# One block for the whole kernel, with the filter spectra made inside the hyena iterations

### What is the reference?

```python
p_x = (rmsnorm(x, norm_w[l]) * (1.0 + scale_x[:, None]) + shift_x[:, None]) @ w_in[l]
y_sx, _, _ = ssd_mixer(p_x[..., COL_XBC:COL_DT], p_x[..., COL_DT:COL_ZH], grid_row_conv, *ssd_p, hf_c, hb_c)
y_hx = hyena_mixer(p_x[..., COL_HY:], grid_row_conv, *hy_p)   # x0 * bidir_fft_conv(x1 * v, h_f, h_b, skip)
x = x + gate_x[:, None] * (merge_groups(p_x, y_sx, y_hx, gnorm_w[l]) @ w_out[l])
# the filters h_f, h_b: three sine layers over 2048 lags, h @ w4, times exp(-t * deltas)
# bidir_fft_conv: F = rfft(filt), U = rfft(u), y = irfft(U * F)[:L] + u * skip
```

### What does the change do?

The four blocks become one, with one set of PSUM banks and semaphores. In the opening, the squares of the tokens are summed on TensorE, and scaling and splitting go quarter by quarter between the first projections. The modulation products write four groups of 32 rows of one bank; the gate's products move into SSD iterations 2 to 5. The sine network stays in the opening. For the rest of the filters, each hyena iteration now makes the spectra of its own 128 channels, in three chunks of three lag slots, and keeps them on chip: the stored spectra, their indirect loads and their memory are gone. The token blocks are placed by a register instead. Filter and token transforms are both products of rounded parts, three passes each. The output part's squares, gating and weight loads are put between the last iteration's steps.

```diff
+            def rounded(out, table, high, low):
+                pe.matmul(out, fwd[:, 0, table], high, start=True, stop=False)
+                pe.matmul(out, fwd[:, 0, table], low, start=False, stop=False)
+                return pe.matmul(out, fwd[:, 1, table], high, start=False, stop=True)
...
+            def take_taps(ct, i):                       # PE; 3 chunks in each iteration
...
+                for m in range(CHUNK_SLOTS):
+                    for side in range(2):
+                        ins = pe.matmul(tr[:, side, m * P:(m + 1) * P], hT[rows, lags], w4[rows, m], start=True, stop=True)
...
+            def weigh_taps(ct, i):                      # DVE
+                done.start(dve.tensor_tensor(out, tr[:, :, 0:CHUNK_LAGS], win, ALU.mult), "taps_done")
...
+            def fold_taps(ct, i):                       # POOL
+                for part, op in enumerate((ALU.add, ALU.subtract)):
+                    add(sd[:, CHUNKS - 1 - i, part], src[:, 0], src[:, 1], "sd_done", op)
...
+            def round_taps(ct, i):                      # ACT
+                act.activation(sd_hi, sd[:, CHUNKS - 1 - i], ACT.Copy).then_inc(S["sd_hi"], 1)
...
+            def low_taps(ct, i):                        # POOL
+                add(sd_low[:, CHUNKS - 1 - i], sd[:, CHUNKS - 1 - i], sd_hi.bitcast(F32), "sd_low", ALU.subtract)
...
+            def transform_filter(ct, g):                # PE; 6 groups of 2 x 3 passes of 384 columns
+                pe.wait_ge(S["sd_low"], CHUNKS * ct + CHUNKS - chunk)
+                wait_pair(use)
+                for n, part in enumerate((half, 1 - half)):
+                    ins = rounded(pair(use)[:, n, 0:CHUNK_LAGS], 2 * half + n, sd_hi[:, part], sd_low[:, chunk, part])
...
-                for out, table, sd in zip(pair(use), (2 * odd, 2 * odd + 1), (odd, 1 - odd)):
-                    ins = pe.matmul(out, fwd[:, table], uT[:, sd, 4 * g:4 * g + 4].rearrange("p b c -> p (b c)"), start=True, stop=True)
+                for n, part in enumerate((half, 1 - half)):
+                    high, low = (u[:, part, 4 * blocks:4 * blocks + 4].rearrange("p b c -> p (b c)") for u in (u_hi, u_low))
+                    ins = rounded(pair(use)[:, n], 2 * half + n, high, low)
...
-            def load_spectra(ct):
-                rows = t["f_spec"].rearrange("c b p n -> (c b p) n")
-                for i in range(NB):
-                    at = bass.IndirectOffsetOnAxis(ap=ring[:, NB * ct + i:NB * ct + i + 1], axis=0)
-                    pool.indirect_dma_start(F[:, i].rearrange("p t c -> p (t c)"), None, rows, at).then_inc(S["f_in"], 16)
```

More of the change, by code:

```diff
@@ L88, in __call__, with packed @@
         return self.arena.buffer(at, [rows, *dims], dt)
+def packed(place, *shapes):
+    sizes = [int(np.prod(shape)) for shape in shapes]
+    whole = place(sum(sizes))
+    at, parts = 0, []
+    for shape, size in zip(shapes, sizes):
+        part = whole[:, at:at + size]
+        parts.append(part.rearrange("p (a b) -> p a b", b=shape[1]) if len(shape) == 2 else part)
+        at += size
+    return whole, parts
 class Signals:
@@ new lines, with program @@
+SCRATCH = {
+    "gate": [1, D],
+    "ys": [KT, P, OWN],
+    "yh": [KT, P, OWN],
+}
+def program(nc, t):
+    with ExitStack() as top:
+        arena = Arena(nc, top)
+        banks = top.enter_context(nc.psum_tensor("banks", [P, 8, BANK], F32))
+        pj, tr, st, ow, dft = banks[:, 0:2], banks[:, 2:4], banks[:, 4:6], banks[:, 6:8], banks[:, 4:8]
+        small = Carve(arena, 0, SMALL)
+        consts, (eye, sides, hy_taps, gn, hy_bias, expo) = packed(small, (P,), (2, NB), (3 * KT, 4), (2 * KT,), (KT,), (2 * SLOTS,))
+        places_row, mod, deltas = small(NB, rows=1, dt=U32), small(2, KT, 2), small(P)
+        x = Carve(arena, X_AT, REST_AT)
+        x_hi, x_lo, ctx = x(KT, SEQ, dt=F32R), x(KT, SEQ, dt=F32R), x(KT, CTX)
+        x_parts = (x_hi, x_lo)
+        x_hi_raw, x_raw = (Carve(arena, X_AT + n * X_WORDS, C_AT)(KT, SEQ) for n in range(2))
+        ada = [Carve(arena, X_AT + 2 * D * k, X_AT + X_WORDS)(2 * D) for k in range(KT)]
+        sums, btok = Carve(arena, REST_AT, W_RAW_AT)(TOK), Carve(arena, REST_AT, W_RAW_AT)(NCH, P)
+        w_raw = Carve(arena, W_RAW_AT, WORK_AT)(KT, P)
+        place = Carve(arena, WORK_AT, ARENA)
+        ssd_w = place(2, 2, KT, P, dt=F32R)
+        conv_at = place.at
@@ L649, in ssd @@
-        ys_out = keep["ys_out"]
-        block = ph.enter_context(nc.Block())
+        dtT = Carve(arena, scratch.at, scratch.at + TOK)(TOK)
+        ln_e, ln_s, ln_q, pos = (scratch(NCH, W2) for _ in range(4))
+        between = ln_q
+        w_dt_raw, w_dt = scratch(KT, W2), scratch(KT, 2 * W2, dt=F32R)
+        dt_consts, (strict, dt_bias, a_neg, pair_eye) = packed(scratch, (2, P), (W2,), (W2,), (W2,))
+        ones_sq = scratch(P)
+        net = Carve(arena, late, late + 2 * NCH * W2 + TOK)
@@ new lines, in program @@
+        feats, w1, w23, fb, turns = net(LAGS, rows=2 * EMB), net(P, rows=2 * EMB), net(2, P), net(4), net(CHUNKS, LAGS // 3)
+        freq = fb[:, 3:4]
+        stat = [place(2 * BANK) for _ in range(3)]
+        s_pad, ones = place(KT, W2), place(1)
+        c_pack, (c_cols, nw, ada_b) = packed(place, (KT, 2), (KT,), (2 * KT,))
+        adder, halves, means, roots = place(W2), place(NCH), place(NCH), place(NCH)
+        assert place.at <= HT_AT
+        gate_w, gate_sum = stat[0:2], stat[2]
+        gate_row = stat[0][0:1]
@@ L659, in ssd @@
         CTX_Q, OWN_Q = QUARTERS, QUARTERS + 1
-        TILES = [tile for pair in zip(WHOLE, OWN_TILES) for tile in pair]
-        FIRST = (0, CTX_Q, 1, 2, 3)
+        FIRST = (0, 1, 2, CTX_Q, 3)
+        IS_B = [tile >= T_B for tile in WHOLE]
+        XS = [k for k in range(N) if not IS_B[k]]
+        PARTS = (T_X1, T_V, T_X0, T_ZH)
+        X1, V, X0, ZH = range(4)
+        HY_TILES = [(ct - after_, part) for ct in range(KT + 1) for part, after_ in ((X1, 0), (X0, 1), (V, 0), (ZH, 1)) if 0 <= ct - after_ < KT]
@@ L666, in ssd @@
             JOBS += [(k, OWN_Q)]
+        JOBS += [(ct, part, q) for ct, part in HY_TILES for q in hy_quarters(part)]
         JOB = {job: n for n, job in enumerate(JOBS)}
-        IS_B = [tile >= T_B for tile in WHOLE]
-        XS = [k for k in range(N) if not IS_B[k]]
-        CONV = [job for job in JOBS if job[0] != "dt" and (job[1] != OWN_Q or IS_B[job[0]])]
-        GROUPS = ((16, 17, 0, 1), (2, 3, 4, 5), (6, 7, 8, 9), (10, 11, 12, 13), (14, 15))
-        FUSED = (1, 5, 7, 3, 4)
-        PARTS = (0, 1, 2, 5, 6, 7, 3, 4)
@@ L679, in normed_by, with last_job_of_tile, weights @@
-        def normed_by(q, k):
-            shared = [n for n in PARTS if n not in FUSED]
-            before = FIRST[:FIRST.index(q)]
-            return sum(KT if n == CTX_Q else len(shared) for n in before) + (k if q == CTX_Q else shared.index(k)) + 1
+        def last_job_of_tile(n):
+            if n < SSD_W:
+                return JOB[(n // 2, OWN_Q if n % 2 else 3)]
+            ct, part = HY_TILES[n - SSD_W]
+            return JOB[(ct, part, hy_quarters(part)[-1])]
+        def weights(n):
+            return ssd_w[:, n % 2] if n < SSD_W else h_w[:, n % 2]
@@ new lines, in _, with add @@
+            for q in FIRST[:2]:
+                take_roots(q)
+            pool.wait_ge(S["dt_hi"], 1)
+            done(pool.tensor_tensor(w_dt[:, :, W2:2 * W2], w_dt_raw, w_dt[:, :, 0:W2].bitcast(F32), ALU.subtract), "dt_split")
+            split(0)
+            for q in FIRST[2:]:
+                take_roots(q)
+            for n in range(1, SSD_W + 1):
+                split(n)
+            def add(out, a, b, name, op=ALU.add):
+                done(pool.tensor_tensor(out, a, b, op), name)
@@ new lines, in _ @@
+            low_taps(0, 1)
+            low_taps(0, 2)
+            for ct in range(1, KT):
+                split(W_AT[(ct - 1, X0)])
+                complex_parts(ct - 1, 0)
+                complex_parts(ct - 1, 1)
+                complex_parts(ct - 1, 2)
+                split(W_AT[(ct, V)])
+                complex_parts(ct - 1, 3)
+                fold_taps(ct, 0)
+                low_taps(ct, 0)
+                fold_taps(ct, 1)
+                split(W_AT[(ct - 1, ZH)])
+                fold_taps(ct, 2)
+                low_taps(ct, 1)
+                low_taps(ct, 2)
+                if ct + 1 < KT:
+                    split(W_AT[(ct + 1, X1)])
@@ new lines, in modulation, with columns @@
+            def modulation(k):
+                pe.wait_ge(ada_in[k], 16)
+                for c in range(4):
+                    ins = pe.matmul(ada_ps[W2 * c:W2 * (c + 1)], s_pad[:, k], ada[k][:, c * BANK:(c + 1) * BANK], start=(k == 0), stop=(k == KT - 1))
+                ins.then_inc(S["ada_mm"], 1)
+            def columns():
+                pe.wait_ge(S["rows_kept"], 1)
+                for m in range(4):
+                    ins = pe.transpose(mod_ps[:, m * P:(m + 1) * P], mod_rows[:, m * P:(m + 1) * P], eye)
+                ins.then_inc(S["mod_mm"], 1)
```

(200 more changed lines are left out.)

1898 lines of the change are left out of this document (864 added, 1034 removed).

### Where does the old version spend its time?

One profiled execution on the slowest core, in us unless ns is written; L12 is line 12 of the kernel. 1 busy time (PEld: TensorE's weight loads), 2 busy tenths in 40 slices (PEclk: granted clock), 3 DMA queues, 4 the chain that ended last, 5 costly groups with the idle time before them and its releaser, 6 DMA issues. The chain is left out here.

```text
span 1260.6 us, 13619 instructions; the slowest of 8 cores (1223.3 to 1260.6 us)
## 1 busy us (share of the span) xinstructions
PE 1142.4 (91%) x5034; PEld 843.0 (67%) x5034; DVE 771.0 (61%) x1221; ACT 399.9 (32%) x594; POOL 403.7 (32%) x268
## 2 busy tenths in 40 slices
PE   6877773799999999999979999999999999998887
PEld 1222331468888888888867878787877777777433
DVE  5279878844874676476682565464637474747434
ACT  3365545643442434243341212121122222222010
POOL 0165765501010110110100444343535363636400
PEclk9898887888888999999998998888899999999899
DMA  9697444001001101101101303131313131213930
GB/s 229 211 314 254 150 171 132 17 17 34 17 18 38 38 22 38 34 17 38 38 22 47 86 32 102 36 100 38 87 35 100 40 99 45 94 53 96 303 104 34
DMA packets 41903, 106.61 MB, mean 85 GB/s; under 512 B 5608, under 2 KB 10154, under 8 KB 40686
## 3 DMA queue, kind: packets, MB, share of 16 engines
q1 hardware_dynamic: 33502, 79.53, 20.4%
q0 software_dynamic: 5120, 16.78, 4.7%
q10 hardware_dynamic: 3216, 9.44, 2.3%
HBM read 85.94 MB, written 19.80 MB: 84 GB/s over the span
## 5 line engine op out<-in xcount | busy, mean ns | idle before, releaser
L122 PE MATMUL banks<-buffer,buffer 128*128 128x512 f32 (+1 forms) x1920 | 433.8, 388 | 5.6 <-PEq L2002 3.0
L122 PEld LDWEIGHTS banks<-buffer,buffer 128*128 128x128 f32 x1920 | 353.7, 199 | 81.6 <-issue 14.6
L122 PE MATMUL b_pj<-buffer,buffer 128*128 128x512 f32 (+2 forms) x1296 | 297.3, 389 | 26.0 <-DVE buffer L1236 26.0
L122 PEld LDWEIGHTS b_pj<-buffer,buffer 128*128 128x128 f32 (+1 forms) x1296 | 229.9, 193 | 78.4 <-issue 29.1
L1690 DVE SCALAR_TENSOR_TENSOR buffer<-banks,buffer,buffer 128x504 f32<-128x504 f32 (+1 forms) x72 | 51.3, 712 | 188.4 <-ACT buffer L1605 187.7
L745 POOL TENSOR_TENSOR buffer<-buffer,buffer 128x1024 fp32r<-128x1024 f32 x20 | 49.5, 2474 | 332.0 <-ACT buffer L955 331.9
L1605 ACT ACTIVATE buffer<-banks,buffer 128x512 f32<-128x512 f32 (+1 forms) x72 | 54.1, 752 | 284.8 <-PE banks L122 284.8
L1115 DVE SCALAR_TENSOR_TENSOR buffer<-b_pj,buffer,buffer 128x504 f32<-128x504 f32 (+2 forms) x52 | 35.5, 682 | 130.1 <-ACT buffer L969 129.7
L1788 POOL TENSOR_TENSOR buffer<-buffer,buffer 128x1024 fp32r<-128x1024 f32 x31 | 74.9, 2416 | 122.4 <-ACT buffer L1590 121.7
L969 ACT ACTIVATE buffer<-b_pj,buffer 128x512 f32<-128x512 f32 (+1 forms) x52 | 37.9, 728 | 205.9 <-PE b_pj L122 170.9
L354 PE MATMUL a_g_ps<-buffer,buffer 128*128 128x512 f32 x144 | 79.8, 705 | 22.2 <-POOL buffer L597 17.2
(11 more groups left out here) (194 smaller groups left out, 1430.2 us busy)
## 6 DMA issues: line engine op xcount, KB each, us to landing
buffer<-in_w_in SPq DMA_DIRECT2D x52, 512.0 KB, 3.9
scratch_f_spec<-buffer SPq DMA_DIRECT2D x16, 1024.0 KB, 4.6
buffer<-in_ada_w SPq DMA_DIRECT2D x8, 1024.0 KB, 10.6
buffer<-in_x_t SPq DMA_DIRECT2D x4, 2048.0 KB, 12.9
buffer<-in_w_out ACTq DMA_DIRECT2D x8, 1024.0 KB, 17.6
buffer<-in_filt_w SPq DMA_DIRECT2D x18, 256.0 KB, 5.0
buffer<-in_ada_w SPq DMA_DIRECT2D x8, 512.0 KB, 9.9
buffer<-in_ctx_t SPq DMA_DIRECT2D x1, 1024.0 KB, 12.4
```

Of the source, the lines that this page charges most:

```text
L122: ins = pe.matmul(out, w[:, a, k], x[b][:, k, at:at + width], start=(k == 0 and n == 0), stop=(k == KT - 1 and n == 2))
```

### What were the times without the change?

| | us |
|---|---|
| time, median of 3 runs (1239.43 to 1315.15) | 1247.06 |
| span of the profiled execution, slowest core | 1260.6 |
| PE busy | 1142.4 (91%) |
| PEld busy | 843.0 (67%) |
| DVE busy | 771.0 (61%) |
| POOL busy | 403.7 (32%) |
| ACT busy | 399.9 (32%) |
| DMA moved | 106.61 MB |

### Faster or slower?

New time over old: 0.9669, so faster.

The changed kernel takes 1202.01 us (median of 4 runs, 1198.99 to 1205.24), where the kernel before takes 1247.15: a ratio of 0.9669, 95% interval 0.9624 to 0.9714. It is faster, by 45 us and not by the 94 us that were forecast.

What follows compares the result with a forecast made beforehand. Once the projections run, TensorE was taken to bound the kernel. From 1244 us: -162 opening, +5 first tile, +58 TensorE work, +25 waits, -20 barriers, first hyena tile and output, giving 1150 us, between 1115 and 1188.

Steps and rivals of the forecast that it cites:

- Main cause of the gain: Opening: with the filters taken out, the first projection starts at 65 us instead of 226.5, so 162 us go.
- TensorE's added work: Hyena part: filter transforms about 49 us, taps about 29, token transforms 20 less, so 58 us longer.
- The rounded token transforms: Hyena part: token transforms on TensorE fall from 63.9 to about 44 us, counted as 20 us saved.
- 3 us of waits in each of eight iterations: Hyena iterations: TensorE waits for the filter chain across four engines, allowed 25 us in all.
- two rivals named beforehand: Unhidden filter chain, about 1270 us; or lower granted clock, about 1% per hundredth. Slower by over 2% had chance 0.02.
- TensorE standing still for 18 us in each iteration: Rival, eight hyena iterations: chain not hidden, 144 us instead of 25, about 1270 us; slower by over 2% had 0.02.
- The lower clock: Rival, called less far out: denser TensorE stream lowers granted clock, about 1% per hundredth; no chance of its own given.
- The missing barriers and the output work spread behind the iterations: Together with the first hyena tile in the last state-space iteration, they give back 20 us.
- 5 us for the opening's tile: After the opening: first tile waits for more token work on VectorE, where gate sums move; 5 us lost.
- give-back of 20 us: Missing barriers, first hyena tile in the last state-space iteration and output work spread behind it: 20 us gained.

### Why was the prediction right about the direction and wrong about the size?

**Main cause of the gain: right.** The kernel got faster, by 45 us (1247.15 to 1202.01 us, ratio 0.9669), because the filters left the opening and the first projection starts as soon as a quarter of the tokens is ready: at 57.9 us, where it started at 226.5. The prediction had it at 65, so 162 us of gain were forecast and 168.6 were measured. The rest of the kernel gave back about 108 us of that in the profiled executions (the slowest cores' spans went from 1260.6 to 1200.0).

**TensorE's added work: right in the sum, in part by luck.** The forecast was 58 us. The filters' 288 rounded passes of 384 columns were priced at 49 us; a pass takes 0.174 us from start to start, 50 us in all. The taps were put at 29 us and take 21 from start to start. The rounded token transforms were to save 20 us and save about 12. The last two misses are 8 us each and cancel: 50 + 21 - 12 = 59.

**The rounded token transforms: mis-sized.** The 20 us came from a busy time of 63.9 us on the slowest core, which held half-speed stretches and the overlap with the projection behind each transform. At full clock a transform of two f32 products took about 1.74 us (1.32 to the start of the projection behind it, which then took 0.42 longer than one without), six rounded passes take 1.36. That is 1.5 us for each iteration. The Trainium skill's "FP8 and Floating Point Precision" (TensorE Precision Notes) has a true f32 product make four passes through the array; three rounded passes for four would save a quarter, and the trace shows 22%.

**The step that failed: 3 us of waits in each of eight iterations.** The prediction saw the chain over four engines and the load on GpSimd, but gave no row for the 3 us and didn't go through the order of GpSimd's program. TensorE waits 7.9 us in each iteration, in two places: 5.0 us for the remainder of V's weights and 2.9 us for that of a chunk of taps, where before it waited 2.1. The sum also had nothing for what a wait does to the clock: behind each wait of 5.0 us TensorE runs on at 1.2 GHz for a while, so a projection of 5.7 us takes 7.2 to 8.6, and the granted clock of the iterations fell from 1.00 to 0.94 or 0.95. An iteration went from 62.4 to 79.0 us on the same core. Of these 16.6 us the work is 7.4 (filters 6.3, taps 2.6, transforms -1.5) and the waits 5.8; the 3.4 us that are left go with the clock and weren't measured apart. Forecast were 10.4. The Trainium skill's "TensorE: Matmul & The Clock Gate" (What's actually happening) says that the throttled clock is the default and activity releases the throttle; the trace agrees, by the half-speed projections behind each wait of 5.0 us.

**Of the two rivals named beforehand** neither came as described. TensorE standing still for 18 us in each iteration would have given 1270 us; it was 7.9. The lower clock was to come from a denser stream; it came from the waits, as the kernel without them has TensorE busy for 93% of an iteration instead of 90% at a higher clock.

**What shows that these waits were the loss.** With only GpSimd's order changed, V's remainder before the complex sums of the third of four rounds and the second chunk's remainder before the fold of the third chunk, the same arithmetic took 1166.94 us (lowest 1146.30) where the changed kernel took 1202.01, and 1200.74 (lowest 1184.65) when it was measured again. The iteration fell from 79.0 to 73.4 us and its clock rose from 0.94 to between 0.98 and 1.00. So two places in one engine's program were worth some 35 to 38 us, beside a miss of 52. GpSimd was busy for only 44% of an iteration, and idle for 4.1 us right before the two complex sums that stood ahead of V's remainder. The remainder's own input was ready 3.4 us before the first of those sums began.

**What the rest is.** Not TensorE's passes: with two of three filter passes left out on top of that, the iteration stayed at 73.4 us on six of eight cores (73.2 and 72.8 on two). Nor its waits or its clock: with GpSimd's order changed, cores with 3.3 us of waits at a clock of 0.98 and cores with 4.9 us at 1.00 took 73.4 us alike. With VectorE's block sum moved behind the weighing of the taps it was 72.8, and a wait of 2.7 us stood at the next chunk. That the chain from products over weighing, folding, rounding and spectra to the next product holds the iteration there is argued from this, not shown: which single link would have to shrink wasn't tried.

**The missing barriers and the output work spread behind the iterations: mis-sized.** They were to give 20 us. On one core with a high clock in both executions the parts of the forecast can be set beside the trace:

| stretch | forecast, us | measured, us |
|---|---|---|
| to the first projection | -162 | -166.5 |
| first projection to first transform back | +26 | +26.0 |
| six hyena iterations | +62 | +99.8 |
| last transforms back and output | -20 | -3.5 |
| span | -94 | -44.3 |

The forecast's row for the second stretch is its 5 us for the opening's tile and the share of filters, transforms and waits of the two iterations whose taps are made there, an estimate from the forecast's own terms; the whole give-back of 20 us is set against the last. The iterations missed by 37.5 us, about what the two moved remainders brought back, the give-back by 16.5 us. How the give-back divides between the barriers, the first hyena tile and the output wasn't tested.

### What carries over to other kernels?

When work moves onto the engines of a tuned pipeline, price the waits from each engine's program order: for every piece that the bounding engine needs, look at what stands before it in its engine's queue and when that piece's own inputs come. Put what waits for nothing ahead of what waits; here two moved lines were worth 35 us, 3% of the kernel. A wait of TensorE of 5.0 us cost 1.5 to 2.8 us more here in the projection behind it, at half speed. And once something else sets the iteration, as here at 73.4 us, neither fewer passes nor a better clock on the busiest engine gains much, though it is busy for 93% of the time.

### What did the runs show of the hardware?

In the changed kernel a half-speed stretch of TensorE stood behind all 56 waits of 5.0 us (seven iterations on eight cores; the projection took 7.2 to 8.6 us instead of 5.7) and behind 21 of the 56 waits of 2.9 us. With the two remainders moved forward in GpSimd's order, no wait in the iterations is longer than 1.7 us, and the clock in them was 1.00 on four cores and 0.98 on four; with VectorE's block sum moved as well, a half-speed stretch stood behind 44 of 56 waits of 2.7 us. So the length of a wait alone doesn't decide it: behind waits of 1.7 us the same projection took 5.74 us in some places and 7.35 in others.

VectorE and GpSimd slow each other. VectorE's product L1977 (two inputs in SBUF, 128 x 512) took 0.69 us alone (in the kernel with the two remainders moved) and 1.68 us beside a GpSimd instruction that also reads two, and GpSimd's sums (L639, 128 x 512) took 1.28 us alone and 2.11 us beside VectorE's block sums L1948 and L1949. Beside VectorE's weighing L1924, which reads one input from the PSUM banks, they took 1.28 us too:

```profile
762.37 1.84 POOL L639 TENSOR_TENSOR buffer<-buffer,buffer 128x768 fp32r<-128x768 f32 x1 [3.15 <-ACT buffer L1483]
763.08 1.68 DVE L1977 TENSOR_TENSOR buffer<-buffer,buffer 128x512 f32<-128x512 f32 x1
...
746.41 1.22 DVE L1948 TENSOR_TENSOR buffer<-buffer 128x1024 f32<-128x1024 f32 x1
746.64 2.11 POOL L639 TENSOR_TENSOR buffer<-buffer 128x512 f32<-128x512 f32 x1 [4.14 <-DVE buffer L1942]
...
754.16 0.95 DVE L1924 TENSOR_TENSOR buffer<-banks,buffer 128x768 f32<-128x768 f32 x1
754.39 1.28 POOL L639 TENSOR_TENSOR buffer<-buffer 128x512 f32<-128x512 f32 x1 [1.49 <-DVE buffer L1942]
```

These are rows of the timeline of the changed kernel's core 5. The Trainium skill's "GPSIMD Engine Reference" (Specifications) says that GpSimd's SBUF interfaces are shared with VectorE, with contention where a VectorE instruction has two SBUF inputs; these rows agree. In the chain that led to V's projection GpSimd's two sums took 2.11 and 1.60 us instead of 1.28 and 1.30, so 1.1 us of its length is that. What it is worth to the kernel's time wasn't tested.
